# Finer first k-tiles, a premasked first bias, reordered ScalarE work and a GpSimd power in a hybrid gMLP and attention layer

## What was changed

Tile 1's weights are loaded and split in three pieces, as tile 0's were, and tile 0's x is split in own tokens (ScalarE) and halo tokens (VectorE). VectorE makes the squares of tile 1 for the RMS sum, which ScalarE made before. The halo mask of the first block is added to a copy of the bias, kept in `probs`, and no longer to the scores in PSUM. ScalarE's list puts `exponentials(0)` and `leave(VA, 1)` ahead of the later splits of U, `steps_hi` ahead of `stack_k_hi(1)`, and `scale_v(0)` behind `probs_hi(2, ...)`; GpSimd makes `step_values` ahead of `split_ws`. The layer norm's inverse root is a GpSimd power of -0.5 with one Newton step on VectorE, in place of a bit-trick start with three Newton steps, and VectorE does other work in between.

```diff
         BESIDE = len(OUT_CHUNKS) - 2
-        FIRST = [slice(0, 2 * P), slice(2 * P, BW), slice(BW, QKV)]
-        X_FIRST = 2 * P
+        PARTS = [slice(0, 2 * P), slice(2 * P, BW), slice(BW, QKV)]
         KV_ORDER = (1, 4, 0, 2, 3)
+        EARLY = 2
         ADD_ORDER = [*range(1, KT), 0]
...
             sp.dma_start(gain[:, :], pre_g).then_inc(gain_in, 16)
-            for c, cols in enumerate(FIRST):
-                sp.dma_start(wq_raw[:, wq_place(0), 1, cols], wq_rows[0][:, cols]).then_inc(first_in[c], 16)
-            for k in range(1, KT):
-                sp.dma_start(xt_raw[:, 1, k, :], x_tiles[k]).then_inc(xt_in[k], 16)
-                sp.dma_start(wq_raw[:, wq_place(k), 1, :], wq_rows[k]).then_inc(wq_in[k], 16)
+            for k in range(KT):
+                if k:
+                    sp.dma_start(xt_raw[:, 1, k, :], x_tiles[k]).then_inc(xt_in[k], 16)
+                if k < EARLY:
+                    for c, cols in enumerate(PARTS):
+                        sp.dma_start(wq_raw[:, wq_place(k), 1, cols], wq_rows[k][:, cols]).then_inc(early_in[k][c], 16)
+                else:
+                    sp.dma_start(wq_raw[:, wq_place(k), 1, :], wq_rows[k]).then_inc(wq_in[k], 16)
                 if k == 2:
...
             pool.memset(prev_keys[:, :], 1.0).then_inc(keys_set, 1)
+            pool.memset(powers[:, :], -0.5).then_inc(powers_set, 1)
             pool.wait_ge(keys_set, 1)
...
 
+            def power_ln():
+                pool.wait_ge(var_set, 1)
+                pool.wait_ge(powers_set, 1)
+                pool.tensor_tensor(rstd_v, var_ln, powers[:, :], ALU.pow).then_inc(power_set, 1)
+
             def bias_v(pair):
...
             mask_ws()
+            step_values()
             split_ws()
-            step_values()
             step_values_lo()
...
             mask_probs(1)
+            power_ln()
             mask_probs(2)
...
 
-            def project_first():
+            def project_early(k):
 
...
                     for part, w in ((0, 0), (0, 1), (1, 0)):
-                        if part == 1:
-                            pe.wait_ge(xt_lo_set, 1)
+                        if part == 0 and w == 0:
+                            pe.wait_ge(xt_hi_set, k + 1)
+                            if k == 0 and c == 2:
+                                pe.wait_ge(xt_halo_set, 1)
+                            pe.wait_ge(early_hi_set[k][c], 1)
                         elif w == 1:
-                            pe.wait_ge(first_lo_set, c + 1)
+                            pe.wait_ge(early_lo_set[k][c], 1)
+                        elif k == 0 and c < 2:
+                            pe.wait_ge(xt_own_lo_set, 1)
                         else:
-                            pe.wait_ge(xt_first_set, 1)
-                            pe.wait_ge(xt_hi_set, 1)
-                            pe.wait_ge(first_hi_set[c], 1)
-                        start = part == 0 and w == 0
+                            pe.wait_ge(xt_lo_set, k + 1)
+                        start = k == 0 and part == 0 and w == 0
                         if c < 2:
                             for j in (2 * c, 2 * c + 1):
-                                pe.matmul(q_banks[j], wq[:, wq_place(0), w, j * P:(j + 1) * P], xt[:, part, 0, P:TOKENS],
+                                pe.matmul(q_banks[j], wq[:, wq_place(k), w, j * P:(j + 1) * P], xt[:, part, k, P:TOKENS],
                                           start=start, stop=False)
...
                             for slot in range(SLOTS):
-                                last = pe.matmul(kv_banks[slot], xt[:, part, 0, token_slice(slot)],
-                                                 wq[:, wq_place(0), w, BW:QKV], start=start and slot < 3, stop=False)
+                                last = pe.matmul(kv_banks[slot], xt[:, part, k, token_slice(slot)],
+                                                 wq[:, wq_place(k), w, BW:QKV], start=start and slot < 3, stop=False)
                 last.then_inc(wq_used, 1)
...
             def project_qkv():
-                project_first()
-                for k in range(1, KT):
+                for k in range(EARLY):
+                    project_early(k)
+                for k in range(EARLY, KT):
 
...
                         pe.wait_ge(x_set, k + 1)
-                        pe.wait_ge(w_set, k)
+                        pe.wait_ge(w_set, k + 1 - EARLY)
                         stop = k == KT - 1 and part == 1
...
                 act.wait_ge(xt_in[k], 16)
-                begin = X_FIRST if k == 0 else 0
+                begin = P if k == 0 else 0
                 copy(xt[:, 0, k, begin:], xt_raw[:, 1, k, begin:], gain[:, k:k + 1]).then_inc(xt_hi_set, 1)
-                if k == 0:
-                    for c in (1, 2):
-                        act.wait_ge(first_in[c], 16)
-                        copy(wq[:, wq_place(0), 0, FIRST[c]], wq_raw[:, wq_place(0), 1, FIRST[c]]).then_inc(first_hi_set[c], 1)
+                if k < EARLY:
+                    for c in range(1 if k == 0 else 0, 3):
+                        act.wait_ge(early_in[k][c], 16)
+                        copy(wq[:, wq_place(k), 0, PARTS[c]], wq_raw[:, wq_place(k), 1, PARTS[c]]).then_inc(early_hi_set[k][c], 1)
                 else:
...
                     act.wait_ge(x_added, n - 2)
-                target = x_squares[:, n % 2, :] if n else x_sum[:, :]
+                target = x_squares[:, n % 2, :]
                 source = xt_raw[:, 1, k, :] if k else x_again[:, :]
...
                 split_qkv(k)
-                if k:
+                if k >= EARLY:
                     square_x(ADD_ORDER.index(k))
...
             leave(VA, 0)
+            steps_hi()
             stack_k_hi(1)
...
             split(U, 0)
-            steps_hi()
-            split(U, 1)
             exponentials(0)
             leave(VA, 1)
+            split(U, 1)
             split(U, 2)
-            split(U, 3)
             stack_q_hi(1)
...
             probs_hi(0, 1)
+            split(U, 3)
             leave(VA, 2)
...
             stack_q_hi(3)
-            scale_v(0)
             leave(U, 3)
...
             probs_hi(2, 1)
+            scale_v(0)
             scale_v(1)
...
 
+            def newton(x, y, tmp):
+                link(dve.tensor_tensor(tmp, y, y, ALU.mult))
+                link(dve.tensor_tensor(tmp, tmp, x, ALU.mult))
+                link(dve.tensor_scalar(tmp, tmp, -0.5, 1.5, ALU.mult, ALU.add))
+                link(dve.tensor_tensor(y, y, tmp, ALU.mult))
+
             def rsqrt(x, y, tmp):
...
                 for _ in range(3):
-                    link(dve.tensor_tensor(tmp, y, y, ALU.mult))
-                    link(dve.tensor_tensor(tmp, tmp, x, ALU.mult))
-                    link(dve.tensor_scalar(tmp, tmp, -0.5, 1.5, ALU.mult, ALU.add))
-                    link(dve.tensor_tensor(y, y, tmp, ALU.mult))
-
-            def first_lo(c):
-                cols = FIRST[c]
-                dve.wait_ge(first_hi_set[c], 1)
-                dve.tensor_tensor(wq[:, wq_place(0), 1, cols], wq_raw[:, wq_place(0), 1, cols],
-                                  wq[:, wq_place(0), 0, cols].bitcast(F32), ALU.subtract).then_inc(first_lo_set, 1)
+                    newton(x, y, tmp)
+
+            def early_lo(k, c):
+                cols = PARTS[c]
+                dve.wait_ge(early_hi_set[k][c], 1)
+                dve.tensor_tensor(wq[:, wq_place(k), 1, cols], wq_raw[:, wq_place(k), 1, cols],
+                                  wq[:, wq_place(k), 0, cols].bitcast(F32), ALU.subtract).then_inc(early_lo_set[k][c], 1)
+
+            def x_lo(k, tokens):
+                return dve.scalar_tensor_tensor(out=xt[:, 1, k, tokens], in0=xt_raw[:, 1, k, tokens], scalar=gain[:, k:k + 1],
+                                                in1=xt[:, 0, k, tokens].bitcast(F32), op0=ALU.mult, op1=ALU.subtract)
+
+            def split_first():
+                own, halo = slice(P, TOKENS), slice(0, P)
+                dve.wait_ge(early_in[0][0], 16)
+                dve.tensor_copy(wq[:, wq_place(0), 0, PARTS[0]], wq_raw[:, wq_place(0), 1, PARTS[0]]).then_inc(early_hi_set[0][0], 1)
+                early_lo(0, 0)
+                dve.wait_ge(xt_hi_set, 1)
+                x_lo(0, own).then_inc(xt_own_lo_set, 1)
+                early_lo(0, 1)
+                dve.wait_ge(xt_in[0], 16)
+                dve.tensor_scalar(xt[:, 0, 0, halo], xt_raw[:, 1, 0, halo], gain[:, 0:1], None, ALU.mult).then_inc(xt_halo_set, 1)
+                dve.wait_ge(xt_halo_set, 1)
+                x_lo(0, halo).then_inc(xt_lo_set, 1)
+                early_lo(0, 2)
 
             def split_qkv(k):
-                if k == 0:
-
-                    dve.wait_ge(first_in[0], 16)
-                    dve.tensor_copy(wq[:, wq_place(0), 0, FIRST[0]], wq_raw[:, wq_place(0), 1, FIRST[0]]).then_inc(first_hi_set[0], 1)
-                    dve.wait_ge(xt_in[0], 16)
```

(79 more changed lines are left out.)

## The program it belongs to

```python
h = rms_norm(x, pre_g)
u, v, a_z, q, k, v_b, b_z = split(h @ w_in)          # 512,512,512, 512,128,128, 512 columns
u, v = gelu(u), gelu(v)
vn = layer_norm(v, ln_g, ln_b)                        # over 512 channels
mixed = einsum('hij,bcjhd->bcihd', tril(w_s), vn) + b_s
y_a = u * mixed * silu(a_z)
# 8 query heads of 64, 2 key/value heads, window of 128, relative bias, one sink logit per head
logits = where(in_window & (key_pos >= 0), q @ k.T / 8 + bias, -1e30)
m = max(max(logits), sink); e = exp(logits - m)
y_b = (e / (sum(e) + exp(sink - m))) @ v_b * silu(b_z)
out = x + rms_norm(concat(y_a, y_b) @ w_out, post_g)
```

## Baseline

| what | value |
|---|---|
| time, median of 3 | 209.97 us (209.48 to 210.04) |
| the profiled execution's own time | 209.44 us |
| span of the slowest core | 207.4 us (all cores 206.2 to 207.4) |
| TensorE busy | 199.3 us, 96% |
| TensorE weight loads | 167.2 us, 81% |
| VectorE busy | 143.7 us, 69% |
| ScalarE busy | 116.2 us, 56% |
| GpSimd busy | 44.4 us, 21% |
| granted TensorE clock, mean of each core | 0.990 to 0.998 |

### Its profile

How to read it: one execution, slowest core, us unless ns; L and a number is a source line. 1 busy time by engine, 2 the same in 40 slices (tenths; PEclk the granted TensorE clock), 3 DMA queues, 4 the chain that set the end, 5 groups by cost and what they waited for, 6 DMA issues and landing times.

```text
span 207.4 us, 2748 instructions; the slowest of 8 cores (206.2 to 207.4 us)
## 1 busy us (share of the span) xinstructions
PE 199.3 (96%) x1010; PEld 167.2 (81%) x1010; DVE 143.7 (69%) x256; ACT 116.2 (56%) x217; POOL 44.4 (21%) x42
## 2 busy tenths in 40 slices
PE   7999999999999999999999999999999999999970
PEld 6789889888887878888788888888888888888870
DVE  0469898495898998796899979939633935352423
ACT  3389748048999359945994774395315561411120
POOL 1012000003550700320039925656000000000000
PEclk9999999999999999999999999999999999999997
DMA  6999995792032860000951306991049203334303
GB/s 122 270 286 314 315 307 195 184 247 78 2 44 66 206 194 0 0 3 11 244 152 41 63 2 131 169 263 46 0 83 242 80 3 101 101 101 104 101 0 101
DMA packets 14140, 25.78 MB, mean 124 GB/s; under 512 B 1376, under 2 KB 4128, under 8 KB 14128
## 3 DMA queue, kind: packets, MB, share of 16 engines
q1 hardware_dynamic: 13552, 24.55, 42.9%
q0 software_dynamic: 288, 0.60, 1.5%
q10 hardware_dynamic: 288, 0.46, 0.8%
HBM read 22.99 MB, written 2.62 MB: 123 GB/s over the span
## 4 chain that ended last, share of the span: by engine, by line
PE 78%; ACT 9%; DVE 4%; DMA 4%; issue 1%; SPq 1%; POOL 1%; DVEq 0%; POOLq 0%
PE wide L433 21%; PE proj_a L433 16%; PE proj_b L433 15%; PE wide L493 7%; PE pv L496 4%; PE pv L595 4%; DMA wq_raw<-in_w_in 4%; PE wide L557 3%; PE proj_a L493 3%; PE wide L496 2%; PE wide L427 2%; ACT probs L772 1%; PE pv L433 1%; ACT L740 1%; ACT q_t L680 1%
## 5 line engine op out<-in xcount | busy, mean ns | idle before, releaser
L433 PE MATMUL wide<-ring,yt 128*128 128x512 f32 (+1 forms) x216 | 44.6, 366 | 0.0
L433 PEld LDWEIGHTS wide<-ring,yt 128*128 128x128 f32 x216 | 37.3, 189 | 6.5
L433 PE MATMUL proj_b<-ring,xt 128*128 128x512 f32 x144 | 35.5, 393 | 0.0
L433 PE MATMUL proj_a<-ring,xt 128*128 128x512 f32 x144 | 35.2, 393 | 0.2 <-ACT v_act L740 0.2
L998 DVE TENSOR_TENSOR ring<-ring_raw,ring 128x1024 fp32r<-128x1024 f32 x24 | 29.3, 1241 | 7.2 <-ACT ring L680 7.0
L433 PEld LDWEIGHTS proj_a<-ring,xt 128*128 128x128 f32 x144 | 26.5, 188 | 5.8 <-ACT v_act L740 0.6
L433 PEld LDWEIGHTS proj_b<-ring,xt 128*128 128x128 f32 x144 | 26.5, 188 | 5.2
L680 ACT ACTIVATE ring<-ring_raw 128x1024 fp32r<-128x1024 f32 x24 | 24.5, 1052 | 7.7 <-DMA ring_raw<-in_w_out 7.7
L364 POOL TENSOR_SCALAR_AFFINE_SELECT probs_t<-probs_t 128x512 fp32r<-128x512 f32 x16 | 15.5, 984 | 45.7 <-ACT probs_t L680 43.5
L821 ACT ACTIVATE squares_out<-wide 128x512 f32<-128x512 f32 (+1 forms) x9 | 4.9, 549 | 27.3 <-PE wide L433 27.3
L493 PE MATMUL wide<-xt,wq 128*128 128x512 f32 x63 | 17.9, 392 | 0.0
(11 more groups left out here) (153 smaller groups left out, 324.6 us busy)
## 6 DMA issues: line engine op xcount, KB each, us to landing
ring_raw<-in_w_in SPq DMA_DIRECT2D x16, 512.0 KB, 6.5
ring_raw<-in_w_out SPq DMA_DIRECT2D x8, 512.0 KB, 6.3
wq_raw<-in_w_in SPq DMA_DIRECT2D x7, 384.0 KB, 9.1
xt_raw<-in_x_turned SPq DMA_DIRECT2D x7, 320.0 KB, 8.9
xs<-in_x_rows SPq DMA_DIRECT2D x4, 512.0 KB, 5.2
out<-xs SPq DMA_DIRECT2D x7, 256.0 KB, 2.7
ws_raw<-in_w_spatial SPq DMA_DIRECT2D x1, 512.0 KB, 13.4
bias_scratch<-bias_row SPq DMA_DIRECT2D x1, 512.0 KB, 8.5
```

The lines of the kernel that those rows point to most:

```text
L433: ins = pe.matmul(target, stationary(part), moving(w), start=(first and part == 0 and w == 0), stop=(last and part == 1))
```

## Timing with the edit

Faster: a run takes 0.53% less time than it did.

The kernel after the change takes 208.77 us as the median of its timed runs, the kernel before 209.86 us in the same comparison; the ratio is 0.9947 with a 95% interval of 0.9931 to 0.9963. That is a gain of 1.1 us where 1.5 was forecast as 209.97 to 208.5, and the time lies in the range given.

A forecast was written before the change was run, and what follows sets the result against it. TensorE was taken to bound the kernel almost everywhere, busy 199.3 of 207.4 us. Terms 0.65 + 0.45 + 0.45 = 1.55 us took 209.97 to 208.4, stated as 208.5, range 207.8 to 209.5.

The forecast's parts named there:

- the direction: Whole kernel: faster, chance 0.82, against 0.13 for the same time and 0.05 for slower.
- two terms: Two later TensorE waits, for ScalarE's v_act and VectorE's normalised probabilities: each was to give about 0.45 us.
- the stop for v_act: TensorE's 0.6 us wait for ScalarE's v_act: ready about 0.95 us sooner, it closes, worth 0.45 us.
- the stop for the probabilities: TensorE's wait for normalised probabilities behind VectorE's layer norm: ready over 1 us sooner, worth about 0.45 us.
- the opening: TensorE's first two weight-load stops, in the opening tile: 0.25 + 0.4 = 0.65 us to be gained.
- the first product: TensorE's start, waiting for VectorE's copy of 256 halo and own tokens until 6.06: some 0.25 us sooner.
- the masked bias: First softmax: bias with halo mask built before the scores, saving two linked halo additions, helping v_act come sooner.
- The second tile: Its weights, rounded whole until 11.3, left TensorE dry 0.4 us; in three pieces that stop goes, 0.4 us.
- a part: Allowance, nowhere placed, that part of a gain may become a smaller new stop: 208.5 said instead of 208.4.
- The strongest counter-case: Layer norm's scaling reaches GpSimd late, spatial mixing waits two or three us, time near 211; slower had chance 0.05.

## Review

### Why the direction and two terms were right, and the sum too large

The main cause: two short stops of TensorE, which was busy 96% of the span, were closed by moving ScalarE and VectorE work behind what TensorE waited for (on VectorE with a chain that a GpSimd power had made shorter), and the opening got somewhat shorter. Over eight cores TensorE's last product ended 1.02 us earlier (200.80 to 199.78), and the kernel 1.1 us (209.86 to 208.77): 0.41 us from the stop for v_act, 0.38 from the stop for the probabilities, 0.36 from the opening, less 0.13 in the output projection. The forecast was a sum of 1.55 us (0.25 and 0.4 in the opening, 0.45 for each stop) and a time of 208.5. The term that was mis-sized most is the 0.65 of the opening, and in it the 0.25 of the first product.

**The stop for v_act, forecast 0.45, measured 0.41.** It was right that a 0.95 us split of ring weights stood in ScalarE's chain. With that one line put back ahead of the exponentials the wait is 0.6 to 0.8 us again and the stretch of TensorE from the relative-bias product, behind four of the eight k-tiles, to the second scores 44.67 us instead of 44.18. It was wrong that the masked bias had a part in it. With the two halo additions put back alone, the stretch stayed at 44.18 us and v_act came only some 0.2 us later. In the kernel before, VectorE's row maximum was ready at 58.45 us (58.28 + 0.17) and ScalarE's table load, which ran until 59.10 (57.82 + 1.28), set the start of the exponentials; removing VectorE work there could move nothing.

**The stop for the probabilities, forecast 0.45, measured 0.38.** VectorE's layer norm ahead of the probabilities, with its root of thirteen small linked steps, was the whole of it. With that root made again by VectorE in the old place, and the rest of the change kept, the stretch between the third and fourth scores was 20.08 us again, exactly that of before, against 19.70 after. The new order alone is not enough: with the long root in the new place, without the power, the old stop stayed away, but the next split of ring weights came late, TensorE waited 1.2 us for it, and the gain was gone (0.9999 of the time before, 0.9948 to 1.0050; by the mean of the core spans 0.05 us of it was left). Whether the power would do in the old order was not run.

**The first product, forecast 0.25 sooner, measured 0.08 later.** This step failed: the forecast took VectorE's copy of x for the only thing that the product waited for. That copy did stand between the landing of the weights and the product, and on the five cores where the weights came last the product follows the start of the weight copy by 0.44 us instead of 0.61, which is 0.17 and not 0.25. The other three had their data early and began when the eleven warm-up products were through, two of them at 5.91 and 5.92 us, one at 5.25; the core that the forecast had read began at 6.12 before, so there the term could give 0.21 at most (an estimate from these starts). And the weights themselves came at 5.33 us as a mean against 5.22: on core 0 the first x tile landed only at 5.71 us and the weights at 6.09, and the product began at 6.53. The landing of transfers, which the change does not steer, was larger than the term. Core 0 and core 3 of the kernel after (start, duration):

```profile
5.71 0.72 ACT L698 ACTIVATE xt<-xt_raw,gain 128x512 fp32r<-128x512 f32 x1 [2.97 <-DMA xt_raw<-in_x_turned]
...
6.53 0.47 PE L491 MATMUL proj_a<-xt,wq 128*128 128x512 f32 x1 [1.36 <-ACT xt L698]
```

```profile
4.37 0.29 DVE L984 CAST wq<-wq_raw 128x256 fp32r<-128x256 f32 x1 [4.37 <-DMA wq_raw<-in_w_in]
...
3.78 2.33 PE L455 MATMUL proj_b<-ones 128*128 128x512 f32 x5
5.91 0.63 PE L491 MATMUL proj_a<-xt,wq 128*128 128x512 f32 x1
```

**The second tile, forecast 0.4, measured 0.44 as a mean, and not on the core that counts.** The pieces did what was said: TensorE reached the relative-bias product 18.68 us after its first product instead of 19.12. Over all profiles of this case it is 18.68 us on the 34 cores of five kernels with this opening and 19.23 on the 16 cores of the two with the old one, so the 0.4 is, if anything, too small as a mean; the first products of the same cores came at 5.93 and 5.97 us, and of the 0.25 nothing is seen. But on the slowest core the gain went into a wait for tile 0's second piece of weights, which landed at 7.7 us where another core had it at 5.9:

```profile
7.75 0.75 ACT L698 ACTIVATE wq<-wq_raw 128x256 fp32r<-128x256 f32 x2 [3.15 <-DMA wq_raw<-in_w_in]
...
8.30 1.62 PE L491 MATMUL wide<-xt,wq 128*128 128x512 f32 x6 [0.34 <-ACT wq L698]
```

The forecast took one core's landing times as those of all. They differ by more than the term: the first piece's copy starts anywhere from 4.37 to 6.09 us. With the old opening put back alone the kernel took 0.9974 of the time before (0.9949 to 0.9999), so the opening is worth 0.27 us by the mean of the core spans (standard error 0.13) and some 0.57 by the ratios; which of these holds for the slowest core is not settled. With tile 1 in one load, but split in three, the time was 0.9956 of before (0.9935 to 0.9977), so no part of the gain is shown to hang on the three separate loads; with intervals this wide a part of some 0.2 us is not excluded.

**What was given back, forecast as "a part" and not placed.** The output projection took 45.07 us instead of 44.94. On cores 0, 1, 3 and 4 TensorE waited 0.3 to 0.4 us there for VectorE's split of the last weights, which was itself behind a landing. TensorE's coming there earlier does not explain it: with the long root in the new place TensorE came there as late as before, at 155.9 us, and the stretch was 45.04 us. Its cause is open.

**The strongest counter-case, that GpSimd would get the layer norm's output so late that the spatial mixing waits two or three us for its split, did not come.** The scaling of v moved back on both engines, but GpSimd had the split of v ready by 120.5 us and the mixing used it at 121.6. How near such a stop was is seen with the long root made in the old place and the rest of the new order kept: there the mixing waited 0.66 us, though for VectorE's attention sums, which GpSimd's work had held up.

### What to carry to other kernels

On an engine that is never idle for long, look for the short waits of its weight loads, follow each to the list of the engine that ended it, and move out of that list whatever is not needed yet; a wait of 0.6 us in the weight loads was worth about 0.4 us of time. Before a chain of small linked steps is moved, ask which step stands behind it in the new place: it must be short there too, or be done by an engine that is idle. Terms that hang on when a transfer lands have to be read from all cores, as the slowest of them sets the time.

### What the hardware showed beyond the forecast

- VectorE and GpSimd hold each other up when VectorE reads two operands from SBUF, and the one that starts second pays. With the layer norm's root made by VectorE ahead of the probabilities again, VectorE's product with the layer norm's gain, on 128x1024, started at 109.80 us, just behind GpSimd's addition of two tensors at 109.74, and took 3.42 us. In the kernel after, the first such product started just ahead of a GpSimd selection with one input and took 1.23 us; it was the selection that took 1.63 us, where others took 0.63 (core 1):

```profile
107.77 1.23 DVE L1183 TENSOR_TENSOR v_act<-v_act,ln_gain 128x1024 f32<-128x1024 f32 x1
```

```profile
107.86 1.63 POOL L372 TENSOR_SCALAR_AFFINE_SELECT probs_t<-probs_t 128x512 fp32r<-128x512 f32 x1
```

A VectorE step on 128x8 that takes 0.17 us elsewhere took 2.32 us. By the Trainium skill, page "SBUF — State Buffer", section "Who interferes with whom", a VectorE instruction with two SBUF inputs contends with a GpSimd instruction that reads SBUF, the lock is exclusive, and the order of issue decides which of them blocks. The trace agrees with all three: the 2.32 us step lies beside GpSimd subtractions of 2.4 us each, the second of which had just begun.
- The masked bias paid this price too. It has one 128x1024 input beside a broadcast one, took 1.76 us, and GpSimd's subtraction beside it 3.38 us where it had taken 2.40.
- A GpSimd power of 128x4 numbers took 1.04 us, about the time of five linked VectorE steps of 0.2 us. It pays as it runs beside other work, and as it replaced nine of them. The Trainium skill, page "GPSIMD Engine Reference", section "4.1 Engine selection", gives elementwise additions, products and maxima on a tile to VectorE, as GpSimd is slower with two inputs. The trace has no power on VectorE beside it; a VectorE product of that size took 0.16 us. The runs show that an idle engine may still be the right one when VectorE's list is what is waited for.
- The same first transfer lands up to 1.7 us apart on the eight cores of one launch (copy of the first weights at 4.37 to 6.09 us).
